# x ahead of the norm's weights with shared products, and expert rows added into the output as they are made

### What is the reference?

```python
mod = silu(c) @ w_ada + b_ada                    # c is one vector, w_ada 1024 x 6144
shift1, scale1, gate1, shift2, scale2, gate2 = split(mod, 6)
h = rms_norm(x, norm1_g) * (1 + scale1) + shift1
proj = h @ w_in
...
x = x + gate1 * (concat([ao, ho]) @ w_out)
h2 = rms_norm(x, norm2_g) * (1 + scale2) + shift2
# top-1 of 4 groups, top-2 experts in it, weights = softmax(top_logits) * group_p
for e in range(16):
    act = silu(h2 @ w_gate[e]) * (h2 @ w_up[e])
    y = y + gates[:, e:e + 1] * (act @ w_down[e])
x = x + gate2 * y
```

### What was edited?

x is loaded whole ahead of the `w_ada` slices, and the last slice comes in two halves into the buffer of the attention output. Of a slice's eight row blocks, VectorE sums five into `acc`, and PE multiplies the other three, and that sum, with one-column matmuls that give the result as columns. The x1 rows are stored straight to the output. Routing also makes a table of gate weights by slot and a table `back` of output rows, which gives the empty slots rows that no other slot of the tile uses. y is weighed as it leaves PSUM, has one buffer, and is added into the output by an indirect transfer with an add, whose issue stands behind the fetch of a later tile on GpSimd. The zeroing of spare y rows during attention, the reload of x1 and the last block are gone.

```diff
-        csil = sb("csil", [P, KD, P])
-        wada = sb("wada1", [P, 3, KD, HALF])
+        wada = [sb(f"wada1{n}", [P, KD, HALF]) for n in range(3)] + [c["ao"]]
+        acc = sb("asum", [P, 4, HALF])
...
+                for j in range(NT // 2):
+                    sp.dma_start(xt[:, 2 * j:2 * j + 2], pairs[j]).then_inc(s_x[j], 16)
                 for n, r in enumerate(order):
-                    sp.dma_start(xt[:, 2 * n:2 * n + 2], pairs[n]).then_inc(s_x[n], 16)
-                    if n == 3:
-                        sp.wait_ge(s_row, 1)
-                    sp.dma_start(wada[:, n % 3], w_ada[:, :, r * HALF:(r + 1) * HALF]).then_inc(s_w[r], 16)
+                    cols = slice(r * HALF, (r + 1) * HALF)
+                    if n < 3:
+                        sp.dma_start(wada[n][:, :, :], w_ada[:, :, cols]).then_inc(s_w[n], 16)
+                    else:
+                        sp.dma_start(wada[n][:, 0:4], w_ada[:, 0:4, cols]).then_inc(s_w[n], 16)
+                        sp.dma_start(wada[n][:, 4:], w_ada[:, 4:, cols]).then_inc(s_w3, 16)
...
-                    for k in range(4 * n + 1, 4 * n + 4, 2):
+                    for k in range(4 * n, 4 * n + 4):
+                        if k in MOD_DVE[n]:
+                            continue
...
+                def row_sums(n):
+
+                    dve.wait_ge(s_w[n], 16)
+                    v.then(dve.tensor_scalar(acc[:, n], wada[n][:, 0], c["scol"][:, 0:1], None, ALU.mult))
+                    for k in BY_DVE[1:]:
+                        if n == 3 and k == 4:
+                            dve.wait_ge(s_w3, 16)
+                        v.then(dve.scalar_tensor_tensor(acc[:, n], wada[n][:, k], c["scol"][:, k:k + 1], acc[:, n],
+                                                        ALU.mult, ALU.add))
+                    dve.nop().then_inc(s_acc, 1)
 
                 def columns(n):
 
-                    dve.wait_ge(s_rt4, 2 * n + 2)
-                    turned = ps[:, 2:4].rearrange("p b (k t) -> p b k t", t=P)
-                    sh, sc = (slice(o + 4 * n, o + 4 * n + 4) for o in (0, KD))
-                    v.did(dve.tensor_tensor(col[:, sh].unsqueeze(2), turned[:, 0, :, 0:1], bgT[:, sh].unsqueeze(2), ALU.add))
-                    v.then(dve.tensor_tensor(col[:, sc].unsqueeze(2), turned[:, 1, :, 0:1], bgT[:, sc].unsqueeze(2), ALU.add))
+                    dve.wait_ge(s_cp, 2 * n + 2)
+                    sc = slice(KD + 4 * n, KD + 4 * n + 4)
+
+                    def halves(t):
+                        return t[:, 0:2 * KD].rearrange("p (a m i) -> p a m i", a=2, m=2)[:, :, n]
+
+                    v.then(dve.tensor_reduce(halves(col), ps[:, 2 * n, 0:8 * KD].rearrange(
+                        "p (a m i s) -> p a m i s", a=2, m=2, s=4)[:, :, n], X, ALU.add))
+                    v.then(dve.tensor_tensor(halves(col), halves(col), halves(bgT), ALU.add))
                     v.then(dve.scalar_tensor_tensor(col[:, sc], col[:, sc], 1.0, bgT[:, 2 * KD + 4 * n:2 * KD + 4 * n + 4],
                                                     ALU.add, ALU.mult))
                     dve.nop().then_inc(s_col, 1)
 
                 def modulate(n):
-                    for k in range(4 * n, 4 * n + 4, 2):
+                    for k in MOD_DVE[n]:
                         v.did(dve.tensor_scalar(c["hT"][:, k], c["hT"][:, k], col[:, KD + k:KD + k + 1],
                                                 col[:, k:k + 1], ALU.mult, ALU.add))
 
+                row_sums(0)
+                row_sums(1)
+                columns(0)
                 dve.wait_ge(s_ev0, NT)
                 dve.wait_ge(s_ev1, NT)
-                columns(0)
-                row_out(2)
-                modulate(0)
-                row_out(3)
+                row_sums(2)
+                row_sums(3)
                 columns(1)
                 modulate(1)
...
-                def product(n):
-
-                    r = order[n]
-                    pe.wait_ge(s_w[r], 16)
-                    if n >= 2:
-                        pe.wait_ge(s_rc, n - 1)
-                    for k in range(KD):
-                        last = pe.matmul(ps[:, n % 2], csil[:, k], wada[:, n % 3, k], start=(k == 0), stop=(k == KD - 1))
-                    last.then_inc(s_row, 1)
-
-                def turn_row(n):
-                    pe.wait_ge(s_rc, n + 1)
-                    if n >= 2:
-                        pe.wait_ge(s_col, 1)
-                    for k in range(4):
-                        last = pe.transpose(ps[:, 2 + n % 2, k * P:(k + 1) * P], row[:, n % 2, k * P:(k + 1) * P],
-                                            c["ident"][:, :])
-                    last.then_inc(s_rt4, 1)
+                def products(n):
+
+                    def slices(own, k0, data):
+                        for n_, (k, stationary) in enumerate(own):
+                            for i in range(4):
+                                at = 4 * (4 * order[n] + i) + k0 + n_
+                                last = pe.matmul(ps[:, n // 2 * 2, at:at + 1], stationary[:, i * P:(i + 1) * P], data(k),
+                                                 start=True, stop=True)
+                        return last
+
+                    def silu_c(k):
+                        return c["scol"][:, k:k + 1]
+
+                    pe.wait_ge(s_w[n], 16)
+                    pe.wait_ge(s_scol, 1)
+                    first = [k for k in BY_PE if k < 4]
+                    slices([(k, wada[n][:, k]) for k in first], 0, silu_c)
+                    if n == 3:
+                        pe.wait_ge(s_w3, 16)
+                    slices([(k, wada[n][:, k]) for k in BY_PE if k >= 4], len(first), silu_c)
+                    pe.wait_ge(s_acc, n + 1)
+                    slices([(0, acc[:, n])], len(BY_PE), lambda k: c["ones"][:, 0:1]).then_inc(s_cp, 1)
 
...
+                for n in range(4):
+                    products(n)
+
+
+BY_DVE, BY_PE = (0, 1, 2, 4, 5), (3, 6, 7)
+MOD_DVE = [(), (4, 5, 6)]
...
-                pool.memset(blank[:, :], 0.0).then_inc(s_blank, 1)
-                pool.wait_ge(s_blank, 1)
-                with pool.Fori(MINT, MAXT) as t:
-                    pool.dma_start(a["y_dram"][ds(t * P, P), :], blank[:, :]).then_inc(s_bl, 16)
...
-                    sp.dma_start(a["x1_dram"][ds(i * P, P), :], x1[:, :]).then_inc(s_st, 16)
+                    sp.dma_start(out[ds(i * P, P), :], x1[:, :]).then_inc(s_st, 16)
...
+                    v.did(dve.tensor_copy(r0[:, :], rk[:, 0]))
+                    v.then(dve.tensor_scalar(exq[:, :], exc[:, :], float(P), None, ALU.mult))
+                    v.then(dve.tensor_tensor(rk[:, :, :], rk[:, :, :], over(exq[:, :], 1, [P, NT, NE]), ALU.add))
...
+                        v.then(dve.tensor_tensor(at_tile[:, n, :, 0], over(f32_[:, :], 1, [P, NT, TS]),
+                                                 over(tilef[:, n], 2, [P, NT, TS]), ALU.is_equal))
+                        v.then(dve.tensor_tensor(at_tile[:, n, :, 1], at_tile[:, n, :, 0],
+                                                 over(wts[:, n], 2, [P, NT, TS]), ALU.mult))
+                        v.then(dve.tensor_tensor(at_tile[:, n, :, 0], at_tile[:, n, :, 0],
+                                                 over(tokf[:, :], 2, [P, NT, TS]), ALU.mult))
+                        dve.nop().then_inc(s_slot, 1)
+
+
+                    v.then(dve.tensor_scalar(past[:, :], nt_[:, :], 1.0, None, ALU.is_equal))
+                    v.did(dve.tensor_tensor(r0[:, :], r0[:, :], past[:, :], ALU.mult))
+                    v.then(dve.tensor_tensor(past[:, :], past[:, :], mm[:, 0], ALU.mult))
+                    v.did(dve.scalar_tensor_tensor(pad_at[:, :], ps[:, 1, 0:NE], tokf[:, 0:1], r0[:, :],
+                                                   ALU.add, ALU.subtract))
+                    v.then(dve.tensor_scalar(nt_[:, :], nt_[:, :], float(P), None, ALU.mult))
+                    v.then(dve.tensor_tensor(nt_[:, :], pad_at[:, :], nt_[:, :], ALU.is_ge))
+                    v.did(dve.tensor_tensor(past[:, :], past[:, :], nt_[:, :], ALU.add))
+                    v.then(dve.tensor_tensor(pad_at[:, :], pad_at[:, :], exq[:, :], ALU.add))
+                    v.then(dve.scalar_tensor_tensor(pad_at[:, :], past[:, :], float(2 * TS * P), pad_at[:, :],
+                                                    ALU.mult, ALU.add))
+                    v.then(dve.tensor_copy(pad_i[:, 0], pad_at[:, :]))
+                    v.did(dve.tensor_scalar(pad_i[:, 1], pad_i[:, 0], P - 1, None, ALU.bitwise_and))
+                    v.then(dve.tensor_scalar(pad_i[:, 2], pad_i[:, 0], P.bit_length() - 1, None, ALU.logical_shift_right))
+                    v.did(dve.tensor_copy(pad_l[:, :], pad_i[:, 1]))
+                    v.then(dve.tensor_copy(pad_t[:, :], pad_i[:, 2]))
+                    v.did(dve.tensor_tensor(pad_tile[:, :, :], over(f32_[:, :], 1, [P, NE, TS]),
+                                            over(pad_t[:, :], 2, [P, NE, TS]), ALU.is_equal))
```

(152 more changed lines are left out.)

40 lines of the change are left out of this document (6 added, 34 removed).

### What does the profiler show before the change?

The page is one execution under the profiler, slowest core; times in us unless marked ns, Lnnn a source line. Parts: engine busy times, 40 slices in busy tenths (PEclk is TensorE's granted clock), DMA queues, the critical chain, the costliest instruction groups (busy, mean ns, idle before and its releaser), DMA issues. The chain is left out here.

```text
span 1526.6 us, 20697 instructions
## 1 busy us (share of the span) xinstructions
PE 1317.7 (86%) x6495; PEld 1060.2 (69%) x6496; DVE 863.7 (57%) x1155; ACT 578.9 (38%) x1100; POOL 216.1 (14%) x159
## 2 busy tenths in 40 slices
PE   5897999998948999999998789936999999999960
PEld 3465686767847787877786578835778888888750
DVE  3254878787841443344345535467766855557855
ACT  4113332323323345434544312216554644446620
POOL 0000000000024431443144000001010001101104
PEclk8998999999968999999997699957999999999985
DMA  9311111100034312121212122237996866666968
GB/s 347 68 28 28 29 28 27 27 0 0 1 112 184 127 21 76 55 76 21 76 57 108 31 83 96 110 121 279 370 344 220 304 232 248 228 251 233 362 230 330
DMA packets 120385, 212.47 MB, mean 139 GB/s; under 512 B 33153, under 2 KB 49561, under 8 KB 120353
## 3 DMA queue, kind: packets, MB, share of 16 engines
q1 hardware_dynamic: 107968, 166.96, 31.9%
q0 software_dynamic: 7920, 28.84, 4.8%
q10 hardware_dynamic: 4464, 16.25, 2.6%
HBM read 179.54 MB, written 32.51 MB: 139 GB/s over the span
## 5 line engine op out<-in xcount | busy, mean ns | idle before, releaser
L160 PE MATMUL ps<-wq,hT 128*128 128x192 f32 x1024 | 182.1, 332 | 13.3 <-ACT cols L936 8.5
L160 PEld LDWEIGHTS ps<-wq,hT 128*128 128x128 f32 x1024 | 167.3, 192 | 19.4 <-ACT cols L936 13.6
L1083 DVE TENSOR_TENSOR ps<-ps,causal 128x128 f32<-128x128 f32 x64 | 19.2, 300 | 192.0 <-PE ps L1128 189.0
L731 PE MATMUL ps<-cols,hT 128*128 128x256 f32 (+1 forms) x512 | 116.6, 387 | 7.1 <-ACT ug L468 7.1
L728 PE MATMUL ps<-hT,cols 128*128 128x512 f32 x256 | 115.1, 605 | 3.4 <-PEq L199 3.4
L731 PEld LDWEIGHTS ps<-cols,hT 128*128 128x128 f32 x512 | 97.3, 192 | 22.5 <-ACT ug L468 8.3
L1515 DVE TENSOR_TENSOR low_d<-raw_d,high_d 128x1024 fp32r<-128x1024 f32 x64 | 74.1, 1221 | 49.7 <-ACT high_d L1510 49.7
L728 PEld LDWEIGHTS ps<-hT,cols 128*128 128x128 f32 x256 | 48.8, 195 | 60.2 <-issue 60.2
L1510 ACT CAST high_d<-raw_d 128x1024 fp32r<-128x1024 f32 x64 | 62.4, 1046 | 74.2 <-issue 51.3
L917 POOL TENSOR_TENSOR wada<-wada,scol 128x4096 f32<-128x4096 f32 x8 | 56.1, 7017 | 237.5 <-PE ps L1164 216.8
L1515 DVE TENSOR_TENSOR low_g<-raw_g,high_g 128x1024 fp32r<-128x1024 f32 x64 | 74.1, 1220 | 20.8 <-ACT high_g L1510 17.7
(11 more groups left out here) (328 smaller groups left out, 2708.7 us busy)
## 6 DMA issues: line engine op xcount, KB each, us to landing
raw_g<-in_w_gate_dram SPq DMA_DIRECT2D x16, 2048.0 KB, 10.9
raw_u<-in_w_up_dram SPq DMA_DIRECT2D x16, 2048.0 KB, 11.5
raw_d<-in_w_down_dram SPq DMA_DIRECT2D x16, 2048.0 KB, 15.3
wada<-in_w_ada_dram SPq DMA_DIRECT2D x12, 2048.0 KB, 12.8
y_dram<-y ACTq DMA_DIRECT2D x23, 512.0 KB, 7.0
cols<-in_w_in_dram SPq DMA_DIRECT2D x16, 512.0 KB, 5.1
y_dram<-blank POOLq DMA_DIRECT2D x15, 512.0 KB, 11.6
wq<-in_w_in_dram SPq DMA_DIRECT2D x24, 256.0 KB, 4.2
```

The source lines that it names most:

```text
L160: last = pe.matmul(ps[:, bank, 0:3 * DH], c["hT"][:, k, i * P:(i + 1) * P], c["wq"][:, k].rearrange("p a d -> p (a d)"), start=(k == 0), s ...
L731: last = pe.matmul(out[:, 0:width], c["hT"][:, k, (u - 4) * P:(u - 3) * P], wv[:, k, 0:width], start=(k == 0), stop=(k == KD - 1))
L1083: v.then(dve.tensor_tensor(d, d, c["causal"][:, :], ALU.add))
```

### How long did it take before?

| | |
|---|---|
| time, median of 3 | 1529.98 us (1529.22 to 1538.08) |
| profiled execution, its own time | 1528.26 us |
| its span | 1526.6 us |
| busy: PE, DVE, ACT, POOL | 1317.7, 863.7, 578.9, 216.1 us |
| transfers | 212.47 MB, mean 139 GB/s |
| y store, 23 of 512 KB, issue to landing, median | 7.0 us |
| down weights, 16 of 2048 KB, issue to landing, median | 15.3 us |
| PE's waits of 1060 to 1484 us | 7.6 us for the last down weights' low part, 3.8 us for `act_`, 3.3 us for `xl` |

### Faster or slower?

New time over old: 0.9771, so faster.

The changed kernel took 1494.68 us (median of 4, 1491.16 to 1497.43) against 1529.6 us before in the same comparison: ratio 0.9771, 95% interval 0.9746 to 0.9796. The profiled execution of the changed kernel has a span of 1493.4 us.

| stage | before | after | difference |
|---|---|---|---|
| start to first projection product | 66.7 | 56.4 | -10.3 |
| projection, HGRN2, attention, output projection, to routing's first instruction | 937.1 | 934.6 | -2.6 |
| routing, to the first gate product | 40.2 | 52.2 | +12.1 |
| tile loop, to the end of the last down product | 439.4 | 437.0 | -2.4 |
| tail | 43.2 | 13.2 | -29.9 |

What follows compares the result with a forecast made beforehand. PE was taken to set the pace between start and tail, 38 to 40 busy of each 40 us. Start, routing, tail, last down load and adds summed as 1530 - 21 + 9 - 32 - 2 + 3 = 1487 us, range 1474 to 1503.

Steps and rivals of the forecast that it cites:

- routing: Between attention's output projection and the tiles: added vector steps and 16 matmuls at 0.22 us, 9 us lost, all on path.
- tile loop: Expert tiles: PE sets the pace; 3 us lost to the adds, 2 us gained at the last down load.
- tail: After the last y: 41.6 us of gathers, multiplies and stores become about 9 us, so 32 us gained.
- the start: First stage: x first and products shared by vector and PE start the projection near 45 us, 20 to 22 us gained.
- The step that failed: After the last w_ada slice: some 3 us of vector work, 1 us of PE, columns and 2.3 us of modulation remain.
- the adds' traffic: Tile loop: adds also read the output, some 0.5 MB more a tile on nearly full transfer engines: 3 us lost.
- the last down load: End of tile loop: its 7.6 us wait in company of the x1 loads, now gone, shrinks: 2 us gained.
- The rival: Tile loop: adds taking 22 us, not 7, stall 23 tiles some 4 us each, near 1575 us; slower given 0.04.

Runs made afterwards that it cites:

- The experts part: Adding transfers, routing tables, no zeroing, no last block, on the norm of the kernel before: 1505.85 us, ratio 0.9838.
- the norm part: Only normalise() of the changed kernel, on the experts of the kernel before, all else as before: 1526.56 us, ratio 0.9953.

### Why was the prediction right, and where it was off?

The forecast was 1487 us in a range of 1474 to 1503; 1494.7 was measured. The direction, the place of the main gain and its size held; two terms of the sum were mis-sized, both in what PE would do, and a third, the tile loop, has the wrong sign. That the time still came within 8 us of the forecast is in part luck: two stages, the tile loop and the stretch ahead of routing, gave 6 us back without a reason in the forecast.

The main cause of the gain is the tail. The final block, 16 gathers, two vector passes a tile and the stores of the output, was replaced by adds into the output that run under the tile loop. The stage behind the last product fell from 43.2 to 13.2 us, and routing, which now makes the tables for the adds, grew from 40.2 to 52.2. With the adds and their tables alone, on the norm of before, the kernel went from 1530.6 to 1505.9 us; in that trace the tail is 30.3 us shorter, routing 12.0 longer and the tile loop 4.2 shorter. The forecast had the tail fall by 32 us. From the last y to the end of the span are left 11.6 us and not the 9 forecast: the last add has landed 7.3 us behind the last y, and 4.2 us follow in which nothing is busy. What the kernel waits for in them is not shown.

**Mis-sized: the start.** The forecast was that x first and shared products would start the projection near 45 us, 21 us sooner than at 66.7. It started at 56.4, 10.3 sooner. The step that failed is that after the last slice only 1 us of PE work would remain. The products with one moving column ran at a granted clock of 0.50 from 30 us on, 6.8 us a slice and one slice after another (5.26 for PE's own three blocks, 1.84 for vector's sum, overlapping a little). So PE set the pace until 52.9 us, 16 us behind the landing of the last slice at 36.8. With 128 equal columns in place of one, and the same weight loads, the clock stood at 1.00 from 30 to 40 us and 0.96 from 40 to 50, PE ended 1.3 us behind vector's last sum as forecast, the projection started at 47.9 us and the kernel took 1487.8 us; with one column in the same form it took 1494.4. So 18.8 us of the 21 were there to be had. The Trainium skill, "TensorE: Matmul & The Clock Gate", section "What's actually happening", says that by default the clock is halved and that activity releases it. The rows agree as to the two levels. Yet from 30 to 50 us PE and its weight loads were busy 9.47 and 10.00 of each 10 us, and the clock stood at 0.50.

**Mis-sized: routing.** The forecast was 9 us lost; it was 12.1. The 16 matmuls of the table for empty slots were priced at 0.22 us each, read off a row of "x32" instructions as if it were 32 matmuls. It was 16, as each float32 matmul there stands as two instructions: 7.20 us, 0.45 for each matmul. So the new 16 took 0.44 us each at a granted clock of 0.50, and 7.0 us stand in the place of 3.5: the whole difference. That all of it is on the path was right: without the table for empty slots routing took 9.0 us less and the kernel 1484.8 us, 9.9 less.

**The tile loop: no stall, as forecast, but the sign missed.** Forecast +1 us in sum (3 lost to the adds' traffic, 2 gained at the last down load), measured -2.4. The loss to the adds' traffic is in no trace: the loop took 431.2 to 437.0 us in the five kernels with adds and 439.2 to 443.6 in the three with stores. The forecast gain at the last down load is not shown either: with x1 no longer loaded beside these weights PE waited 3.9 us for them in the changed kernel, where it had waited 7.6, but 4.8, 5.6, 7.8 and 8.3 us in the other four with adds. What shortens the loop stays open. The rival, that the single y buffer would stall each tile on the add, did not come about (its 1575 us is some 7 more than its own terms give: 22 - 18.5 us in 23 tiles are 80 us, or 1568): an add landed in 9.3 us (median of 23, 16.1 the longest) against tiles of 437 / 23 = 19 us. Vector waited for it four times, 16.0 us in all, and none of PE's waits in the loop is for it. The Trainium skill, "DMA: Bandwidth & Descriptors", section "Rules for kernel authors", sends transfers that add through GpSimd. So it is here, on the software queue, at 1.6 us (median) of GpSimd for each issue.

**Missing from the sum: the zeroing.** No term was for the 7.5 MB of zero rows that the changed kernel no longer writes at the start of attention. In the trace of before PE waited 4.8 us for the first query weights beside them, and in the changed kernel not at all. In the measured gain nothing of it is clear: from the first projection product to routing are 937.1 us before and 934.1 to 938.9 in the five kernels without any zeroing. It shows where x first and the shared products stand alone, with the zeroing and the last block of before. That kernel took 1526.6 us (median of nine, 1517 to 1537; by the interval of the ratio 2 to 13 us gained), with a wait of 10.6 us in its slowest execution. With the zeroing moved to where GpSimd stands idle it took 1516.8 us, 9.8 less, and the wait was gone. By the medians the two parts of the change bring 4.1 and 24.8 us alone and 34.9 together. The experts part taking away what ate the norm part's lead would explain that, but the 6 us between are within what the interval of the norm part leaves open.

The two spans differ by 33.2 us where the sum had 43. The start fell short by 10.7, routing by 3.1 and the tail by 2.1; the loop (3.4) and the middle (2.6, no more than executions differ by) gave 6 back. The medians differ by 34.9 us, which leaves the time 7.7 above the forecast.

### What carries over to other kernels?

Price a chain of small matmuls at both levels of the clock, and by the count of matmuls in the code and not of instructions in a row; where one-column products leave PE at half clock, wider products under the same weight loads may cost next to nothing and give the clock back (here 6.9 us of the kernel's time). A last pass that gathers and adds can be hidden under the loop that makes its rows, if what it needs (tables, unique rows) is not made bare on the path: here 12 of 30 us went back that way. When a transfer is moved or removed, look at what stood beside it: 7.5 MB of zeros that no one waited for made PE wait 4.8 and 10.6 us for the first weights of the next stage.

### What did the runs show of the hardware that was not expected?

With one moving column to each 128x128 weight load, after transposes of 128 columns at 1.00, PE fell to a granted clock of 0.50, and stayed there from 30 to 50 us while it was busy 9.47 and 10.00 of each 10 us. In the changed kernel the fall came in an idle stretch, between 29.5 and 30 us. In the trace of the kernel with the new norm and the old experts it came at 27 us, while PE was busy without a gap:

```profile
27.00:28.00 1.00, 1.00 (x7) 1.00 (x6) 0.93 (x3) 0.00 (x0) 0.00 (x0) 0.53 1.05 408
```

In the same place with 128 columns the clock stood at 1.00, through an idle stretch of 1.92 us as well. The 24 instructions took 2.84 us there against 2.74 us for one column at full clock, and the weight loads under them 2.76 us in both: the weight loads set the time, and the columns were nearly free.

An indirect transfer of 512 KB that adds into memory landed 9.3 us after its issue (median of all 23), where the plain store before had 7.1 us. The last one, alone on the transfer engines, took 6.2 us.
